# Feed-forward channel pairs on one core: weight sums beside the preceding pair, down tiles between products 2/5 and 6/7, product 7 ahead of 3, and a half tile cut at its middle

## The chip, the core and the metric

The kernel runs on one core of a Trainium2 chip. The metric is the device time of one execution in microseconds (us), taken as the median of the runs. The engines are TensorE (PE, matmuls; PEld is its weight load), VectorE (DVE), ScalarE (ACT), GpSimd (POOL) and SyncE (SP, which issues most DMAs). Each engine works through its own queue of instructions, and they meet at semaphores.

## What is computed

One layer of a hybrid decoder for 512 prompt tokens and 32 sample tokens, 1024 wide, in float32: a mixer of convolution and differential attention, cross attention, and a feed-forward part with a causal convolution. The change touches the last part above all:

```python
def causal_dwconv(x, prefix, w, b):
    width = w.shape[0]
    t = x.shape[1]
    xp = jnp.concatenate([prefix.astype(x.dtype), x], axis=1)
    y = b
    for j in range(width):
        y = y + w[j] * xp[:, j:j + t]
    return y, xp[:, -(width - 1):]

def conv_ffn(h, prefix, w_up, conv_w, conv_b, w_down):
    up = h @ w_up
    c, new_state = causal_dwconv(up, prefix, conv_w, conv_b)
    g, u = c[..., :D_FF], c[..., D_FF:]
    return (jax.nn.silu(g) * u) @ w_down, new_state
```

Here `D_FF` is 2816, so there are 22 blocks of 128 channels, each with a gate half and an up half.

## The kernel before

**Matmuls.** Activations lie with channels on the partitions and all 544 tokens in two halves of 272 columns. Each float32 operand is split in a high and a low part, and each product is three matmuls: high by high, low by high, high by low. A weight tile is 8 blocks of 128x128 (a down tile of the groups here has 4), so a tile is 8 x 3 x 2 = 48 matmuls, a down tile 24.

**Weights.** SP loads a tile into `w_raw`, a ring of four; ACT copies its high part to `w_hi` (a ring of three, L1511), DVE subtracts to make `w_lo` (L1847). A tile's first matmul waits until its `w_lo` is there (L1127). In the schedule the steps `w_hi` and `w_lo` of tile f+2 stand in the steps of tile f.

**Channels of the feed-forward part.** They come in five groups. For a plain channel i, PE runs a gate tile and an up tile. DVE then multiplies the result by the norm's factor into `up_pad` (step `up_in`, L2001 and L2002); ACT makes the first tap of the convolution (`taps`, L1769), DVE the other two (L2010, L2012); ACT applies silu and DVE multiplies gate and up halves (`gate`, L2017, L2019); ACT and DVE split the outcome into `a_hi` and `a_lo` (`act`, L1778, L2023). Beside the channels of a group stand the eight down tiles of the group before, two for each of its first four channels.

**Pairs.** The eight odd channels 5 to 19 (`PAIRED`) are done as a pair of gate and up tile by seven products of half size (step `prod`, q the pair, r the product from 1 to 7), in a Strassen-like scheme. A product is 4 x 3 = 12 matmuls. Products 1 and 2 take the loaded weights (`p_raw`, split in `p_hi` and `p_lo`, halves 0 and 1), 7 and 3 the second half of it after it was changed in place, and 5, 6, 4 take weight sums: step `sums` is four DVE additions (L2049 to L2053) that make `t_raw`, which is split into `t_hi` (ACT) and `t_lo` (DVE) by step `pair_split`. Products accumulate on each other in three PSUM banks: 6, 7 and 4 follow on 1's bank, 3 on 5's; each is read (`pair_out`) by ACT (1, 5, 6, 4) or DVE (2, 3, 7) into `y_pair` before the next adds to it. The gate half of the pair is complete with products 5, 6, 7 and 3, the up half with 1, 2 and 4. `p_lo` lies where `p_raw` lay and `t_lo` where `t_raw` lay, so the next pair's loads and sums wait until the products that read them are done.

**Order.** `make_ffn_order` writes PE's order by hand, `make_schedule` the order of steps, which every engine walks in turn, taking the parts that are its own. Around pair q (channel i), before the change, PE does: gate tile and up tile of i-1, two down tiles, products 1, 2, 5, 6, a down tile, products 3, 7, a down tile, product 4, and then the gate tile of i+1. On DVE, behind the gate tile of i-1: `up_in`, `w_lo`, `taps`, `sums`, `p_lo` half 0; behind the up tile: `up_in`, `w_lo`, `taps`, `gate`, `a_lo`; behind the first down tile `w_lo`, the addition to x (L1979) and `t_lo`. Beside the last down tile: `up_in` of the pair's gate half, `w_lo` of the next up tile, `taps`. Behind product 4: `up_in`, `taps`, `gate`, `a_lo` of the pair.

**The first half tile.** Far ahead of this, the tile (in, u, 0) of the input projection is done in two pieces, with key scores of the sample group and its new token between them (`half_tile`, L1286 to L1290); `begun` is the number of weight blocks in the first piece, 7 of 8.

Of the kernel before, what the change touches and what calls it, by code (L numbers as in the profile page):

```python
# [89 lines left out]
def make_ffn_order():  # L90

    order = []
    for g, group in enumerate(FFN_GROUPS):
        for j, i in enumerate(group):
            beside = [(f"down{g - 1}", "add", n) for n in (2 * j, 2 * j + 1)] if g and j < 4 else []
            if i in PAIRED:
                q = PAIRED.index(i)
                order += [("prod", q, r) for r in (1, 2, 5, 6)] + beside[:1]
                order += [("prod", q, r) for r in (3, 7)] + beside[1:] + [("prod", q, 4)]
            else:  # L100
                order += [("up", "gate", i), ("up", "up", i)] + beside
    return order + [(LAST_DOWN, "add", n) for n in range(KT)]
# [51 lines left out]
BY_ACT, BY_DVE = (1, 5, 6, 4), (2, 3, 7)  # L154


def make_schedule():
# [187 lines left out]
    for j, (phase, kind, n) in enumerate(FFN_ORDER):  # L345
        if phase == LAST_DOWN:
            break
        if phase == "prod":
            q, r, i = kind, n, PAIRED[kind]
            s.append(("prod", q, r))  # L350
            if r == 2:
                s.append(("pair_out", q, 1))
            if r == 5:
                s += [("pair_out", q, 2), ("pair_split", q, 1)]
            if r == 6:
                s.append(("pair_out", q, 5))
            if r == 7:
                s.append(("pair_out", q, 3))
            if r == 4:
                s += [("pair_out", q, 4), ("pair_load", q + 1), ("up_in", i, 1), ("taps", i, 1), ("gate", i), ("act", i)]  # L360
            continue
# [3 lines left out]
        if phase != "up":  # L365
            q = FFN_ORDER[j - 1][1] if FFN_ORDER[j - 1][0] == "prod" else None
            if q is None:
                s += hi + lo + [("add", f)]
                if FFN_ORDER[j - 1][0] == "up" and FFN_ORDER[j - 1][2] + 1 in PAIRED:
                    s.append(("pair_split", PAIRED.index(FFN_ORDER[j - 1][2] + 1), 2))  # L370
            elif FFN_ORDER[j - 1][2] == 6:
                s += hi + [("pair_out", q, 6)] + lo + [("add", f)]
            else:
                s += hi + [("pair_out", q, 7), ("up_in", PAIRED[q], 0)] + lo + [("taps", PAIRED[q], 0), ("add", f)]
            continue
# [8 lines left out]
        if not second and soon is not None:  # L384
            s += [("sums", soon), ("pair_split", soon, 0)]
        if second:
            s.append(("gate", i))
            if i < 4:
                s.append(("blend", i))
            s.append(("act", i))  # L390
# [128 lines left out]
def build(nc, t):  # L519
    ctx = ExitStack()  # L520
    with ctx:
# [317 lines left out]
        def _(sp):  # L839
# [83 lines left out]
            for step, uses, latest in NUMBERED:  # L923
# [38 lines left out]
                if kind == "pair_load" and arg < len(PAIRED):  # L962
                    for j, kind_col in enumerate((D_FF, 0)):
                        if arg:
                            wait_product(sp, arg - 1, (2, 7)[j])
# [138 lines left out]
        def _(pe):  # L1104
# [95 lines left out]
            def product(q, r, latest):  # L1200
# [17 lines left out]
                if r == 6:  # L1218
                    wait_pair_out(pe, q, 1)
                if r == 3:  # L1220
                    wait_pair_lo(pe, q, 1)
                    wait_pair_out(pe, q, 5)
                if r == 7:
                    wait_pair_out(pe, q, 6)
# [31 lines left out]
            for step, uses, latest in NUMBERED:  # L1256
# [29 lines left out]
                elif kind in ("tile", "half_tile") and arg not in BY_HALF:  # L1286
                    kt = TILES[arg]["kt"]
                    begun = kt - 1 if arg in HALVED else PARTS[arg]
# [205 lines left out]
        def _(act):  # L1494
# [29 lines left out]
            for step, uses, latest in NUMBERED:  # L1524
# [265 lines left out]
                elif kind == "pair_split":  # L1790
# [5 lines left out]
                    if q:  # L1796
                        wait_product(act, q - 1, (2, 7, 4)[part])
                    src, dst = (t_raw[:, :, :, :], t_hi[:, :, :, :]) if part == 2 else (p_raw[:, part, :, :], p_hi[:, part, :, :])
                    act.activation(dst, src, ACT.Copy).then_inc(sem("pair_hi"), 1)
# [24 lines left out]
        def _(dve):  # L1824
# [39 lines left out]
            for step, uses, latest in NUMBERED:  # L1864
# [115 lines left out]
                elif kind == "up_in":  # L1980
# [9 lines left out]
                    if i in PAIRED:  # L1990
                        q = PAIRED.index(i)
                        y = y_pair[:, 1 - j, :]
                        wait_pair_out(dve, q, 7)
# [397 lines left out]
```

## Time and profile before

| | |
|---|---|
| Time before, median of 3 runs | 889.99 us (888.72 to 891.05) |
| The profiled execution's own time | 890.15 us |
| Its span, first to last instruction | 888.3 us |
| PE busy | 854.2 us (96%), 6884 matmuls |
| DVE busy | 558.7 us (63%) |
| ACT busy | 365.2 us (41%) |
| POOL busy | 67.7 us (8%) |
| Granted TensorE clock, mean | 0.993 |

The span and all rows are of one profiled execution. Shares of busy time are averages over the whole span. The feed-forward part runs from about 480 us to the end; the pairs lie between about 529 and 815 us. In a row of the timeline stand the start, the length, the engine, the line of the kernel, the operation, what it writes and reads, shapes, how many were merged, and in brackets how long the engine was idle before it and who ended that. Matmuls overlap in the array, so a matmul is drawn with some 0.29 us though the next starts 0.125 us after it.

### The profile page before, as it was taken

Reading aid. Unit: us, or ns where it says so; the run is one execution under the profiler, and the core shown is the slowest. Engines: PE = TensorE matmul, PEld = TensorE weight load, DVE = VectorE, ACT = ScalarE, POOL = GpSimd, SP = SyncE. Lnnn points to the kernel's source line nnn. Section 1 sums busy time; section 2 is a strip of 40 time slices with the busy share of each in tenths; the row PEclk is TensorE's granted clock in tenths of the full one; section 3 lists DMA queues with packets and bytes.
Section 4 is the critical chain, followed back from the end, with each engine's and each line's share of the span. In section 5 each row is a group of like instructions: output and inputs, shape, how many; then the busy total and the mean of one; then the engine's idle time right before and its main releaser. Section 6 shows DMA issues by size and latency. Waiting matters only on the chain.

```text
span 888.3 us, 17354 instructions
## 1 busy us (share of the span) xinstructions
PE 854.2 (96%) x6884; PEld 801.0 (90%) x6884; DVE 558.7 (63%) x981; ACT 365.2 (41%) x652; POOL 67.7 (8%) x149
## 2 busy tenths in 40 slices
PE   6999989999999999999999998999999999999995
PEld 6988777789999999876999998999999999999994
DVE  6444236678574732465455997878678787786654
ACT  6302133365453611354334663344333343443352
POOL 2320000000000000000001220100001000000200
PEclk9999999999999999999999999999999999999998
DMA  8898679631134555498234222322223322231222
GB/s 300 264 367 287 217 281 325 245 96 48 50 97 126 172 209 182 166 361 303 65 95 131 84 60 72 104 96 75 84 72 107 96 72 84 72 128 52 91 72 101
DMA packets 50146, 131.25 MB, mean 148 GB/s; under 512 B 5939, under 2 KB 8503, under 8 KB 49810
## 3 DMA queue, kind: packets, MB, share of 16 engines
q1 hardware_dynamic: 48064, 124.40, 42.1%
q0 software_dynamic: 1712, 5.62, 1.8%
q8 instruction: 55, 0.90, 0.4%
q14 instruction: 25, 0.20, 0.1%
q10 hardware_dynamic: 290, 0.12, 0.1%
HBM read 123.12 MB, written 7.00 MB: 146 GB/s over the span
## 4 chain that ended last, share of the span: by engine, by line
PE 64%; DVE 13%; issue 4%; ACT 4%; DVEq 0%; ACTq 0%
PE proj L1160 37%; PE proj L1116 3%; PE proj L1177 2%; ACT conv L1769 2%; DVE conv L2010 2%; PE proj L1179 2%; PE proj L1178 2%; PE score L1411 2%; PE score L1244 1%; PE score L1242 1%; PE score L1243 1%; DVE t_lo L2062 1%; DVE conv L2012 1%; PE score L1377 1%; DVE up_pad L2001 1%
## 5 line engine op out<-in xcount | busy, mean ns | idle before, releaser
L1511 ACT ACTIVATE w_hi<-w_raw 128x1024 fp32r<-128x1024 f32 (+2 forms) x128 | 119.1, 931 | 130.9 <-PE proj L1160 101.3
L1160 PE MATMUL proj<-a_hi,w_hi 128*128 128x272 f32 (+1 forms) x740 | 160.6, 291 | 9.9 <-DVE w_lo L1870 6.5
L1160 PE MATMUL proj<-a_lo,w_hi 128*128 128x272 f32 (+1 forms) x740 | 158.2, 288 | 0.0
L1847 DVE TENSOR_TENSOR w_lo<-w_raw,w_hi 128x1024 fp32r<-128x1024 f32 (+2 forms) x128 | 137.0, 1070 | 33.5 <-ACT w_hi L1511 33.4
L1160 PE MATMUL proj<-a_hi,w_lo 128*128 128x272 f32 (+1 forms) x740 | 157.9, 288 | 0.0
L1160 PEld LDWEIGHTS proj<-a_hi,w_hi 128*128 128x128 f32 x740 | 118.2, 189 | 18.2 <-DVE w_lo L1870 6.5
L1160 PEld LDWEIGHTS proj<-a_lo,w_hi 128*128 128x128 f32 x740 | 118.8, 189 | 0.0
L1160 PEld LDWEIGHTS proj<-a_hi,w_lo 128*128 128x128 f32 x740 | 118.3, 189 | 0.0
L1160 PE MATMUL proj<-d_hi,w_hi 128*128 128x272 f32 x448 | 92.5, 287 | 0.0
L1160 PE MATMUL proj<-d_lo,w_hi 128*128 128x272 f32 x448 | 92.1, 287 | 0.0
L1160 PE MATMUL proj<-d_hi,w_lo 128*128 128x272 f32 x448 | 92.1, 288 | 0.0
L1769 ACT ACTIVATE conv<-up_pad,fvec 128x560 f32<-128x560 f32 x44 | 37.7, 857 | 110.2 <-DVE up_pad L2002 110.1
L1160 PEld LDWEIGHTS proj<-d_lo,w_hi 128*128 128x128 f32 x448 | 70.0, 188 | 0.0
L1160 PEld LDWEIGHTS proj<-d_hi,w_lo 128*128 128x128 f32 x448 | 69.8, 188 | 0.0
L1160 PEld LDWEIGHTS proj<-d_hi,w_hi 128*128 128x128 f32 x448 | 69.8, 188 | 0.0
L1092 POOL COPY f_state<-up_pad 128x18 f32<-128x18 f32 x44 | 30.9, 703 | 356.0 <-DVE up_pad L2002 356.0
L1177 PE MATMUL proj<-a_hi,w_hi 128*128 128x272 f32 x160 | 48.6, 304 | 0.0
L1179 PE MATMUL proj<-a_hi,w_lo 128*128 128x272 f32 x160 | 46.8, 293 | 0.0
L1178 PE MATMUL proj<-a_lo,w_hi 128*128 128x272 f32 x160 | 46.7, 292 | 0.0
L2010 DVE SCALAR_TENSOR_TENSOR conv<-up_pad,fvec,conv 128x560 f32<-128x560 f32 x44 | 35.8, 814 | 16.7 <-ACT conv L1769 16.7
L1979 DVE TENSOR_TENSOR x<-proj,x 128x544 f32<-128x544 f32 x39 | 28.1, 721 | 27.0 <-PE proj L1160 27.0
L2012 DVE SCALAR_TENSOR_TENSOR conv<-up_pad,fvec,conv 128x560 f32<-128x560 f32 x44 | 35.3, 802 | 1.6
(360 smaller groups left out, 1652.4 us busy)
## 6 DMA issues: line engine op xcount, KB each, us to landing
w_raw<-in_w_up SPq DMA_DIRECT2D x28, 512.0 KB, 3.5
w_raw<-in_w_in SPq DMA_DIRECT2D x21, 512.0 KB, 4.2
early_pages<-in_cache_k SPq DMA_DIRECT2D x32, 256.0 KB, 5.6
pages<-in_cache_v SPq DMA_DIRECT2D x32, 256.0 KB, 5.5
c_pages<-in_cache_mem_k SPq DMA_DIRECT2D x16, 512.0 KB, 6.5
c_pages<-in_cache_mem_v SPq DMA_DIRECT2D x16, 512.0 KB, 5.9
p_raw<-in_w_up SPq DMA_DIRECT2D x16, 512.0 KB, 5.0
w_raw<-in_w_down SPq DMA_DIRECT2D x32, 256.0 KB, 2.6
```

What stands on the lines that cost most here:

```text
L1092: pool.tensor_copy(f_state[:, j * FT + i, :].rearrange("p (b w) -> p b w", w=2), free_dims(pad, SEQ, [(6, 1 + DEC_BATCH), (1, 2)])).then_i ...
L1116: mm = pe.matmul(proj[part][:, rows, :], act[:, k, rows * P:(rows + 1) * P], wt.rearrange("p a b -> p (a b)"), start=(k == 0 and a == 0), ...
L1160: mm = pe.matmul(tile_banks(n)[:, half, 0:width], wt, act[:, at, half * HALF:half * HALF + width], start=(k == 0 and a == 0), stop=(k == w ...
L1177: pe.matmul(out, w_h, a_hi[:, k, cols], start=(k == 0), stop=False)
L1178: pe.matmul(out, w_h, a_lo[:, k, cols], start=False, stop=False)
L1179: mm = pe.matmul(out, w_l, a_hi[:, k, cols], start=False, stop=(k == KT - 1))
L1511: act.activation(w_hi[:, n % W_HI_RING, 0:kt, :], w_raw[:, n % W_RING, 0:kt, :], ACT.Copy).then_inc(w_hi_ready, 1)
L1769: act.activation(conv[:, j, 0:CONV], up_pad[:, j, i % 2, 0:CONV], ACT.Identity, bias=fvec[:, 6 * FT + n:6 * FT + n + 1], scale=fvec[:, n:n ...
L1847: dve.tensor_tensor(w_lo[:, n % W_RING, 0:kt, :], w_raw[:, n % W_RING, 0:kt, :], w_hi[:, n % W_HI_RING, 0:kt, :].bitcast(F32), ALU.subtrac ...
L1979: dve.tensor_tensor(held, out[:, :, 0:HALF], held, ALU.add).then_inc(tile_out[arg % 2], 1)
L2010: done(dve.scalar_tensor_tensor(out=out, in0=pad[:, 1:1 + CONV], scalar=fvec[:, 2 * FT + n:2 * FT + n + 1], in1=out, op0=ALU.mult, op1=ALU ...
L2012: dve.scalar_tensor_tensor(out=out, in0=pad[:, 2:2 + CONV], scalar=fvec[:, 4 * FT + n:4 * FT + n + 1], in1=out, op0=ALU.mult, op1=ALU.add) ...
```

## The change

PE's order around a pair becomes: products 1, 2, a down tile, products 5, 6, a down tile, products 7, 3, 4. The weight sums of pair q+1 move from the gate tile of the channel between the pairs to the steps behind product 4 of pair q (the first pair's stay); `t_hi` is made by a step of its own, `pair_hi`, behind the gate tile; `p_lo` of half 1 goes behind the addition of the first of the two down tiles. The pair's `up_in(i, 0)` goes behind product 3, its `taps(i, 0)` to the steps of product 4; the `w_lo` of the next up tile (`late`) goes behind the pair's `gate`. The `act` step of the plain channels 4 to 18 goes to the down tile behind them. The load of the second half of the next pair's weights waits for product 3 in place of 7, and DVE's copies are counted in the order 2, 7, 3. The tile (in, u, 0) is cut after 4 of its 8 blocks.

```diff
--- before.py
+++ after.py
@@ -95,8 +95,8 @@
             beside = [(f"down{g - 1}", "add", n) for n in (2 * j, 2 * j + 1)] if g and j < 4 else []
             if i in PAIRED:
                 q = PAIRED.index(i)
-                order += [("prod", q, r) for r in (1, 2, 5, 6)] + beside[:1]
-                order += [("prod", q, r) for r in (3, 7)] + beside[1:] + [("prod", q, 4)]
+                order += [("prod", q, r) for r in (1, 2)] + beside[:1] + [("prod", q, r) for r in (5, 6)]
+                order += beside[1:] + [("prod", q, r) for r in (7, 3, 4)]
             else:
                 order += [("up", "gate", i), ("up", "up", i)] + beside
     return order + [(LAST_DOWN, "add", n) for n in range(KT)]
@@ -151,7 +151,8 @@
 VALUES = range(TILE["mem", "value", 0], TILE["mem", "value", KT - 1] + 1)
 FFN_FIRST = TILE[FFN_ORDER[0]]
 PRODUCTS = [(q, r) for phase, q, r in FFN_ORDER if phase == "prod"]
-BY_ACT, BY_DVE = (1, 5, 6, 4), (2, 3, 7)
+BY_ACT, BY_DVE = (1, 5, 6, 4), (2, 7, 3)
+ACT_LATER = [i for i in range(len(FFN_GROUPS[0]), FT) if i not in PAIRED and i < FFN_GROUPS[-1][4]]
 
 
 def make_schedule():
@@ -349,29 +350,32 @@
             q, r, i = kind, n, PAIRED[kind]
             s.append(("prod", q, r))
             if r == 2:
-                s.append(("pair_out", q, 1))
-            if r == 5:
-                s += [("pair_out", q, 2), ("pair_split", q, 1)]
+                s += [("pair_out", q, 1), ("pair_out", q, 2)]
             if r == 6:
-                s.append(("pair_out", q, 5))
-            if r == 7:
-                s.append(("pair_out", q, 3))
+                s += [("pair_out", q, 5), ("pair_out", q, 6)]
+            if r == 3:
+                s += [("pair_out", q, 7), ("pair_out", q, 3), ("up_in", i, 0)]
             if r == 4:
-                s += [("pair_out", q, 4), ("pair_load", q + 1), ("up_in", i, 1), ("taps", i, 1), ("gate", i), ("act", i)]
+                s += [("taps", i, 0), ("pair_out", q, 4), ("pair_load", q + 1), ("up_in", i, 1), ("taps", i, 1), ("gate", i)]
+                s += [("w_lo", late)] + [("sums", q + 1)] * (i + 2 in PAIRED) + [("act", i)]
             continue
         f = TILE[phase, kind, n]
         hi, lo = split_next(f)
         s.append(("tile", f))
         if phase != "up":
             q = FFN_ORDER[j - 1][1] if FFN_ORDER[j - 1][0] == "prod" else None
-            if q is None:
+            if q is not None and FFN_ORDER[j - 1][2] == 6:
+                late = f + 2
+                s += hi + [("add", f)]
+            else:
                 s += hi + lo + [("add", f)]
-                if FFN_ORDER[j - 1][0] == "up" and FFN_ORDER[j - 1][2] + 1 in PAIRED:
-                    s.append(("pair_split", PAIRED.index(FFN_ORDER[j - 1][2] + 1), 2))
-            elif FFN_ORDER[j - 1][2] == 6:
-                s += hi + [("pair_out", q, 6)] + lo + [("add", f)]
-            else:
-                s += hi + [("pair_out", q, 7), ("up_in", PAIRED[q], 0)] + lo + [("taps", PAIRED[q], 0), ("add", f)]
+                if q is not None:
+                    s.append(("pair_split", q, 1))
+                if FFN_ORDER[j - 1][0] == "up":
+                    i = FFN_ORDER[j - 1][2]
+                    if i + 1 in PAIRED:
+                        s.append(("pair_split", PAIRED.index(i + 1), 2))
+                    s.append(("act", i))
             continue
         i, second = n, kind == "up"
         soon = PAIRED.index(i + 1) if i + 1 in PAIRED else None
@@ -382,12 +386,13 @@
             s.append(("blend_lo", i - 1))
         s.append(("taps", i, int(second)))
         if not second and soon is not None:
-            s += [("sums", soon), ("pair_split", soon, 0)]
+            s += [("sums", soon)] * (soon == 0) + [("pair_split", soon, 0), ("pair_hi", soon)]
         if second:
             s.append(("gate", i))
             if i < 4:
                 s.append(("blend", i))
-            s.append(("act", i))
+            if i < len(FFN_GROUPS[0]) or i not in ACT_LATER:
+                s.append(("act", i))
 
     s += [("half_tile", TILE[LAST_DOWN, "add", n]) for n in range(2)]
     for n in range(KT - 1):
@@ -962,7 +967,7 @@
                 if kind == "pair_load" and arg < len(PAIRED):
                     for j, kind_col in enumerate((D_FF, 0)):
                         if arg:
-                            wait_product(sp, arg - 1, (2, 7)[j])
+                            wait_product(sp, arg - 1, (2, 3)[j])
                         sp.dma_start(p_raw[:, j, :, :], t["w_up"][(kind_col + PAIRED[arg] * P) // P, :, :, :]
                                      ).then_inc(sem(f"slot_landed1_{j}"), 16)
                 if kind == "scale":
@@ -1217,11 +1222,11 @@
                         pe.wait_ge(sem("blend_lo"), 4)
                 if r == 6:
                     wait_pair_out(pe, q, 1)
+                if r == 7:
+                    wait_pair_lo(pe, q, 1)
+                    wait_pair_out(pe, q, 6)
                 if r == 3:
-                    wait_pair_lo(pe, q, 1)
                     wait_pair_out(pe, q, 5)
-                if r == 7:
-                    wait_pair_out(pe, q, 6)
                 if r == 4:
                     wait_pair_out(pe, q, 7)
                 out = bank[name][:, 0:HALF]
@@ -1285,7 +1290,7 @@
                     values(arg)
                 elif kind in ("tile", "half_tile") and arg not in BY_HALF:
                     kt = TILES[arg]["kt"]
-                    begun = kt - 1 if arg in HALVED else PARTS[arg]
+                    begun = PARTS[arg] if arg not in HALVED else kt // 2 if arg < FFN_FIRST else kt - 1
                     if kind == "half_tile" or begun < kt:
                         tile(arg, latest, *((0, begun) if kind == "half_tile" else (begun, kt)))
                 elif kind == "v_out":
@@ -1787,16 +1792,20 @@
                 elif kind == "blend_lo":
                     act.wait_ge(sem("blend_raw"), arg + 1)
                     act.activation(e_hi[:, arg, :, :], e_raw[:, arg, :, :], ACT.Copy).then_inc(sem("blend_hi"), 1)
-                elif kind == "pair_split":
+                elif kind == "pair_split" and step[2] < 2:
                     q, part = step[1:]
                     if part == 0:
                         act.wait_ge(sem("slot_landed1_0"), 16 * (PAGE_AREA.count(1) + q + 1))
                     else:
                         act.wait_ge(sem("sums_made"), q + 1)
                     if q:
-                        wait_product(act, q - 1, (2, 7, 4)[part])
-                    src, dst = (t_raw[:, :, :, :], t_hi[:, :, :, :]) if part == 2 else (p_raw[:, part, :, :], p_hi[:, part, :, :])
-                    act.activation(dst, src, ACT.Copy).then_inc(sem("pair_hi"), 1)
+                        wait_product(act, q - 1, (2, 3)[part])
+                    act.activation(p_hi[:, part, :, :], p_raw[:, part, :, :], ACT.Copy).then_inc(sem("pair_hi"), 1)
+                elif kind == "pair_hi":
+                    act.wait_ge(sem("sums_made"), arg + 1)
+                    if arg:
+                        wait_product(act, arg - 1, 4)
+                    act.activation(t_hi[:, :, :, :], t_raw[:, :, :, :], ACT.Copy).then_inc(sem("pair_hi"), 1)
                 elif kind == "pair_out" and step[2] in BY_ACT:
                     q, r = step[1:]
                     wait_product(act, q, r)
@@ -1990,7 +1999,7 @@
                     if i in PAIRED:
                         q = PAIRED.index(i)
                         y = y_pair[:, 1 - j, :]
-                        wait_pair_out(dve, q, 7)
+                        wait_pair_out(dve, q, 3)
                         if j:
                             wait_pair_out(dve, q, 4)
                         mine, few, taken = prompt(y), samples(y), sem("pair_scaled")
```

## Rows read from the trace of the kernel before

**Rows 1.** The page, part 1: busy us (share of the span) xinstructions of each engine.

```profile
PE 854.2 (96%) x6884; PEld 801.0 (90%) x6884; DVE 558.7 (63%) x981; ACT 365.2 (41%) x652; POOL 67.7 (8%) x149
```

**Rows 2.** Who waited for whom, 529 to 805 us: us in total, times, longest us.

```profile
PE T L1242 <- DVE t_lo L2062: 7.8, 7, 1.1
...
PE proj L1160 <- DVE w_lo L1847: 3.3, 8, 1.3
...
PE T L1242 <- issue: 1.2, 1, 1.2
```

**Rows 3.** Timeline, PE: start us, us, engine line op out<-in, shapes, xcount [idle <-releaser].

```profile
667.51 0.29 PE L1242 MATMUL score<-d_hi,t_hi 128*128 128x272 f32 x1
...
669.02 0.41 PE L1160 MATMUL proj<-d_hi,w_hi 128*128 128x272 f32 x2
...
680.98 0.41 PE L1160 MATMUL proj<-a_hi,w_hi 128*128 128x272 f32 x2
```

**Rows 4.** Timeline, PE from product 2 to product 5 of one pair.

```profile
690.40 0.29 PE L1244 MATMUL T<-d_hi,p_lo 128*128 128x272 f32 x1
...
691.80 0.39 PE L1242 MATMUL T<-e_hi,t_hi 128*128 128x272 f32 x1 [1.11 <-DVE t_lo L2062]
```

**Rows 5.** Timeline, the second down tile of that pair and its weights.

```profile
683.66 0.68 DVE L1847 TENSOR_TENSOR w_lo<-w_raw,w_hi 128x512 fp32r<-128x512 f32 x1
...
684.39 0.52 PE L1160 MATMUL proj<-a_hi,w_hi 128*128 128x272 f32 x2 [0.24 <-DVE w_lo L1847]
```

**Rows 6.** Timeline, DVE before these weights.

```profile
681.82 1.23 DVE L2062 TENSOR_TENSOR p_lo<-p_raw,p_hi 128x1024 fp32r<-128x1024 f32 x1
...
682.96 0.68 DVE L2001 TENSOR_TENSOR up_pad<-proj,rstd 128x512 f32<-128x512 f32 x1
```

**Rows 7.** Timeline, DVE and PE behind product 7, the next tile's start among them.

```profile
700.93 0.42 PE L1160 MATMUL proj<-a_hi,w_hi 128*128 128x272 f32 x2
...
701.13 0.44 DVE L2068 TENSOR_TENSOR y_pair<-score,y_pair 128x272 f32<-128x272 f32 x1 [1.08 <-PE score L1244]
...
701.71 0.69 DVE L2001 TENSOR_TENSOR up_pad<-y_pair,rstd 128x512 f32<-128x512 f32 x1
...
702.42 1.22 DVE L1847 TENSOR_TENSOR w_lo<-w_raw,w_hi 128x1024 fp32r<-128x1024 f32 x1
...
703.59 0.84 DVE L2010 SCALAR_TENSOR_TENSOR conv<-up_pad,fvec,conv 128x560 f32<-128x560 f32 x1
```

**Rows 8.** Timeline, DVE beside product 4 and the gate tile behind it.

```profile
668.04 0.80 DVE L2012 SCALAR_TENSOR_TENSOR conv<-up_pad,fvec,conv 128x560 f32<-128x560 f32 x1
...
668.76 0.72 DVE L1979 TENSOR_TENSOR x<-proj,x 128x544 f32<-128x544 f32 x1
...
669.76 0.69 DVE L2001 TENSOR_TENSOR up_pad<-y_pair,rstd 128x512 f32<-128x512 f32 x1 [0.28 <-ACT y_pair L1806]
...
671.64 0.81 DVE L2010 SCALAR_TENSOR_TENSOR conv<-up_pad,fvec,conv 128x560 f32<-128x560 f32 x1 [1.09 <-ACT conv L1769]
...
672.48 0.80 DVE L2012 SCALAR_TENSOR_TENSOR conv<-up_pad,fvec,conv 128x560 f32<-128x560 f32 x1
...
673.99 0.18 DVE L2019 TENSOR_TENSOR gated<-conv 128x32 f32<-128x32 f32 x1
```

**Rows 9.** The page, part 6: DMA issue, xcount, KB each, us to landing.

```profile
p_raw<-in_w_up SPq DMA_DIRECT2D x16, 512.0 KB, 5.0
```

**Rows 10.** Timeline, ACT and PE behind the first half tile.

```profile
119.87 0.60 ACT L1663 ACTIVATE norm_area<-score 128x512 f32<-128x512 f32 x1 [9.94 <-PE score L1356]
...
124.09 0.28 PE L1179 MATMUL proj<-a_hi,w_lo 128*128 128x272 f32 x1
...
127.03 0.83 PE L1377 MATMUL score<-k_t,q_t 64*128 64x128 f32 x4 [2.65 <-ACT more_pages L1696]
```

**Rows 11.** Stretches: us, each engine's busy us (xcount), then PEclk, DMA share, GB/s.

```profile
129.10:132.45 3.35, 3.35 (x17) 3.26 (x15) 2.77 (x6) 1.13 (x6) 0.00 (x0) 0.50 0.01 5
...
535.00:538.68 3.68, 2.36 (x18) 2.14 (x18) 3.26 (x6) 0.69 (x1) 0.67 (x2) 1.00 0.43 94
```

## The prediction

> **What bounds the kernel now.** I read the page first: TensorE (PE) is busy for 854.2 of 888.3 us [rows 1], so little more than 34 us can be won by any reordering, and only where PE stands still. Next I read who waited for whom over the stage of the pairs. Of the stops there, two kinds repeat once for each of the eight channel pairs: product 5 waits for VectorE's (DVE's) t_lo, 7.8 us in seven waits and 1.2 in an eighth that the view puts down to "issue", and a down tile waits for w_lo, 3.3 us in eight waits, the longest 1.3 [rows 2]. A product is 12 matmuls: product 4 starts at 667.51 and the gate tile behind it at 669.02, so 1.51 us; gate and up tile are 96 matmuls from 669.02 to 680.98, so 0.125 us a matmul, 5.98 us a tile, and 2.99 for a down tile of 24 [rows 3]. Against this pitch I measure the stops by starts, since the drawn ends of matmuls overlap: the last matmul of product 2 starts at 690.40 and product 5 at 691.80, which is 1.40 where 0.125 is due, so 1.27 us lost; the first matmul afterwards takes 0.39 for 0.29, another 0.10 [rows 4]. The second down tile starts at 684.39, 3.41 after the first (680.98), so 0.42 lost and 0.10 for the restart; DVE's w_lo for it began at 683.66 and took 0.68 [rows 3, 5]. DVE is the engine that feeds both stops, so the whole question is what DVE does in which order.
>
> **Why it is late now.** In the gate tile before a pair DVE makes the four weight sums, then p_lo (681.82), and only then may take the up tile's result (682.96) [rows 6], though that tile was done by 680.98. Everything behind slides, t_lo too.
>
> **Part 1: sums and t_hi earlier, product 5 one down tile later.** The sums leave the gate tile (a tensor op on 128x512 is 0.68 [rows 5], four are some 2.8 us), t_hi is made one tile earlier, and product 5 comes a down tile (2.99 us) later. t_lo was late by 1.4; it will have over 3 us to spare. The eight stops go: 8 x (1.27 + 0.10) = -11.0 us. I see no bound at which they stay: t_lo's inputs are all older. If their cover is gone they cost what they cost now.
>
> **Part 2: what the moved steps push together.** Product 7 goes ahead of 3, and 3 now stands directly before 4. The gate half of a pair (up_in(i,0)) needs product 3, so it can start only as product 4 begins; before, it ran beside a down tile. The diff puts on DVE, in this order: up_in(i,0), taps(i,0), up_in(i,1), taps(i,1), gate(i), then w_lo of the next up tile, then the sums, then a_lo. Before, that w_lo stood directly behind up_in(i,0), at 702.42, long before its tile [rows 7]. DVE works in order, so all of this chain now stands before the up tile. Counting from the start of product 4 = 0:
> - pair_out 3 begins 0.20 after the next PE work (700.93 to 701.13), and up_in follows 0.58 later (701.71): up_in(i,0) at 0.78 [rows 7].
> - From up_in to the first tap 1.88, nearly all of it waiting for ScalarE's tap (701.71 to 703.59, and 669.76 to 671.64 with nothing between) [rows 7, 8]: 2.66. Second tap 0.84 later, next step 0.72 after that (671.64 to 672.48; 668.04 to 668.76): up_in(i,1) at 4.22 [rows 8].
> - From up_in(i,1) to the small product of the gate 4.23 (669.76 to 673.99), and 0.10 on: w_lo at 8.55 [rows 8]. It takes 1.22 (702.42) [rows 7], and PE starts 0.05 after its w_lo's end (683.66 + 0.68 to 684.39) [rows 5]: 9.82.
> PE wants the up tile at 1.51 + 5.98 = 7.49. So it stands for 2.33 us, plus 0.10, after each of the eight pairs: 8 x 2.43 = +19.4 us. The bounds: each step above occurs in the same company in the trace, so I give the chain 0.3 either way, 2.4 us in all. ScalarE covers its part: its tap for the gate half would start at 1.76 and hold pair_out 4 back to about 2.6, which nobody wants before 4.22.
>
> What stands behind the late w_lo: the sums to about 12.5, a_lo, up_in of the next gate tile at 13.2 (a_lo counted like the 0.68 of a 128x512 op [rows 5]), taps, p_lo at 16.6, up_in of the up tile 1.14 later (681.82 to 682.96) [rows 6], w_lo of the second down tile 0.70 later, done at 19.1. PE, late itself, wants it at 9.82 + 0.10 + 5.98 + 2.99 = 18.9. So the small stop before the second down tile stays, near 0.3 for 0.42. For seven pairs that is -0.1 each. At the first pair the sums stay in the gate tile, and t_hi (made in front of that tile's w_hi on ScalarE) makes it 0.2 worse: -0.5 us together; bounds -3.5 (all gone) and +1.
>
> The queues: SP now holds the second p_raw load of the next pair until product 3 is done, so until about 0.2 after product 4's start. Landing takes 5.0 us [rows 9], so it is there by 5.5 and the sums come at 9.7; were they earlier, they would wait for it. The w_raw load queued behind it on SP waits for the gate tile's end at 7.5 anyway. POOL's copies keep their place behind up_in, 0.9 us after it, and hide in DVE's wait for the tap. Products 7, 3 and 4 wait for results at least a product old (pair_out 7 is done 0.65 us into product 3): nothing. The a_lo steps of the unpaired channels, p_lo of the second half and the first copies of the products move too; each has a tile or more before its reader, so they cost nothing, and at most the small stop's 0.4 if one slips.
>
> **Part 3: the first half tile.** The tile (in, u, 0) is cut at 4 of 8 weight blocks, so 18 of its 48 matmuls move behind the key scores: 18 x 0.125 = 2.25 us. ScalarE's chain for the sample group (from 119.87, with the weight split and VectorE's steps behind it) starts earlier by that; PE, which stops after 124.09 until 127.03 for it [rows 10], loses 2.25 less. PE's own work is unchanged in sum.
>
> Behind that stop the rows show the granted clock at 0.50 (1.2 GHz) from 129.10 to 132.45, with 17 matmuls in 3.35 us where 17 x 0.125 = 2.1 would do: 1.2 us [rows 11]. With 0.7 us idle instead, no fall is to be expected, since the stretch with the 1.3 us stop, 535.00 to 538.68, kept 1.00 (2.4 GHz) [rows 11]. Part 3: -2.25 - 1.2 = -3.5 us; bounds 0 (the start that is won is lost again in the next stage) and -3.5.
>
> **What a new stop does to the clock.** A stop of 1.3 to 1.5 us left the clock at full, one of 2.65 us idle was followed by a fall [rows 10, 11]. The new ones, 2.33, lie between, nearer to the second. I take half of the eight as followed by a fall. Each costs 1.2 us and saves the 0.4 of the small stop behind it (PE then comes after w_lo): 4 x 0.8 = +3.3; bounds 0 and 8 x 0.8 = 6.6.
>
> The Trainium skill's page "TensorE: Matmul & The Clock Gate", section "Why this matters for your kernels", ties a throughput drop to idle gaps longer than any in this trace; the row here has a fall after 2.65 us, so the measurement decides that a shorter gap can be enough. By the page no new stop would bring a fall, and the sum would be the first rival's.
>
> **The sum.** Against the profiled execution's own 890.15 us (span 888.3 and 1.85 around it; the median is 889.99, 0.16 less): -11.0 - 0.5 - 3.5 + 19.4 = +4.4, and +3.3 for the clock: +7.7, so 897.8, about 898.
>
> **The rivals.**
> - The stops come but the clock holds: 890.15 + 4.4 = 894.5. For it: the two stretches with shorter stops at full clock. Against: the one long stop [rows 11].
> - On the other side: the chain between product 3 and the late w_lo is shorter than added up, so that the up tile hardly waits. Its place is DVE's two idle waits for ScalarE's first tap, 1.09 each [rows 8]: were both gone, the stop would be 0.15, and the time 890.15 - 15.0 + 2.0 = 877. Without falls the gains and losses are equal where the stop is 15.0 / 8 - 0.10 = 1.78, that is where the chain of 9.82 is 0.55 shorter; from there on the kernel is faster. Against it: the wait for the tap shows in both halves alike, and ScalarE has nothing queued that could start sooner.
> - The chain is some 0.4 to 0.8 shorter by small savings: within 887.5 to 892.5.
> - The change doesn't do what it says: t_lo is late all the same, because sums and t_hi are held by something new (the p_raw load). Then -11.0 is missing: about 909. The 3 us to spare speak against it.
>
> **How the numbers follow.** Forecast, stops with some falls (895.5 to 903.5): 0.45. Stops without falls: 0.28. A much shorter chain, faster: 0.12. Somewhat shorter, no change: 0.10. t_lo late: 0.05. The range reaches down to no falls with the chain's and the small stop's bounds (894.5 - 2.4 - 2.6 = 889.5) and up to all eight falls with the chain's bound (894.5 + 6.6 + 2.4 = 903.5). A measurement tells about 0.3% (2.7 us) from no change: faster 0.12, same 0.12, slower 0.76, some of the second case falling into "same" where several bounds meet.
>
> **What the profile would show.** Right: no idle before product 5; eight stops of about 2.3 us before up tiles, released by DVE's w_lo, which starts some 8.5 us after product 4; some stretches behind them at clock 0.5; the stop at 124 to 127 down to about 0.5. Wrong: up tiles without a stop, or t_lo still named as a releaser.

## The result and the profile after

The changed kernel takes 895.21 us (median of 8, 893.62 to 897.65) against 889.69 us (median of 8, 886.89 to 891.05) for the kernel before on the same chip: a ratio of 1.0068, 95% interval 1.0051 to 1.0086. It is slower, by 5.5 us. Its profiled execution took 895.95 us, with a span of 894.1; the one of before took 890.15 with 888.3, so the profile has +5.8 to explain.

The page after, span and part 1, answers [rows 1]; below it a group of the page's part 5, the first matmuls of the up tiles (busy us, mean ns of one, idle us just before and what ended it).

```profile
span 894.1 us, 17354 instructions
PE 856.5 (96%) x6884; PEld 804.2 (90%) x6884; DVE 555.7 (62%) x981; ACT 364.4 (41%) x652; POOL 60.7 (7%) x149
...
L1165 PE MATMUL proj<-d_hi,w_hi 128*128 128x272 f32 x448 | 95.2, 294 | 17.2 <-DVE w_lo L1856 17.2
```

PE still has 96%, and 2.3 us more busy time than before with the same 6884 matmuls. What changed shows in the waits. After, who waited for whom from 529 to 815 us, which answers [rows 2] (the stage begins 4.4 us earlier). The eight waits are seven before up tiles and one before the first pair's second down tile; the eighth up tile's lies behind this stretch:

```profile
PE proj L1165 <- DVE w_lo L1856: 16.5, 8, 2.1
```

Product 5's eight waits for t_lo are gone. In their place stand stops of up to 2.1 us of idle time for w_lo. The timeline shows where. DVE and PE from product 3 of one pair to the up tile behind it (start us, us, engine line op out<-in, shapes, xcount, [idle before <-releaser]); this answers [rows 7] and [rows 8]:

```profile
665.32 0.29 PE L1247 MATMUL score<-d_hi,t_hi 128*128 128x272 f32 x1
...
665.52 0.44 DVE L2077 TENSOR_TENSOR y_pair<-T,y_pair 128x272 f32<-128x272 f32 x1 [1.04 <-PE T L1249]
...
666.09 0.69 DVE L2010 TENSOR_TENSOR up_pad<-y_pair,rstd 128x512 f32<-128x512 f32 x1
...
667.97 0.80 DVE L2019 SCALAR_TENSOR_TENSOR conv<-up_pad,fvec,conv 128x560 f32<-128x560 f32 x1 [1.08 <-ACT conv L1774]
...
671.40 0.80 DVE L2019 SCALAR_TENSOR_TENSOR conv<-up_pad,fvec,conv 128x560 f32<-128x560 f32 x1 [1.08 <-ACT conv L1774]
...
673.85 1.22 DVE L1856 TENSOR_TENSOR w_lo<-w_raw,w_hi 128x1024 fp32r<-128x1024 f32 x1
...
672.57 0.41 PE L1165 MATMUL proj<-d_hi,w_lo 128*128 128x272 f32 x2
...
675.12 0.69 PE L1165 MATMUL proj<-d_hi,w_hi 128*128 128x272 f32 x2 [2.14 <-DVE w_lo L1856]
```

Product 4 starts at 665.32. DVE takes the copy of product 3 at +0.20, the gate half at +0.77, its first tap at +2.65 (1.08 of that idle, for ScalarE's tap), the up half's first tap at +6.08, and reaches w_lo at +8.53. PE restarts at +9.80. Its last matmul before that started at 672.69, so start to start is 2.43 where 0.125 is due: 2.31 us lost. All eight up tiles behind a pair show 2.43.

Stretches behind the first, second and fourth of these stops, which answer [rows 11] (us, busy us and xcount of PE, PEld, DVE, ACT, POOL, then PEclk, DMA share, GB/s):

```profile
562.70:566.00 3.30, 3.30 (x17) 3.30 (x16) 3.23 (x7) 0.00 (x0) 0.00 (x0) 0.50 0.00 0
600.70:604.00 3.30, 3.30 (x26) 3.30 (x27) 3.23 (x6) 0.00 (x0) 0.00 (x0) 1.00 0.00 1
675.35:678.65 3.30, 3.30 (x16) 3.30 (x16) 3.23 (x6) 0.00 (x0) 0.00 (x0) 0.50 0.00 0
```

Behind the first, fourth and seventh stop the granted clock is 0.50 (1.2 GHz) for a stretch, behind the others it stays at 1.00 (2.4 GHz). The starts of the up tiles price such a fall; four of them in a row:

```profile
562.16 0.51 PE L1165 MATMUL proj<-d_hi,w_hi 128*128 128x272 f32 x2 [2.15 <-DVE w_lo L1856]
...
600.65 0.52 PE L1165 MATMUL proj<-d_hi,w_hi 128*128 128x272 f32 x2 [2.15 <-DVE w_lo L1856]
...
713.62 0.51 PE L1165 MATMUL proj<-d_hi,w_hi 128*128 128x272 f32 x2 [2.15 <-DVE w_lo L1856]
...
750.75 0.52 PE L1165 MATMUL proj<-d_hi,w_hi 128*128 128x272 f32 x2 [2.14 <-DVE w_lo L1856]
```

From the first to the second, with a fall, 38.49 us; from the fifth (713.62) to the sixth (750.75), without one, 37.13. Of the seven such distances the three with a fall are 38.49 to 38.51 and three of the others 37.11 to 37.13 (37.36 in the third pair), so a fall costs some 1.37. Before, a pair took 36.42 (669.02 [rows 3] back to 632.60).

The first half tile: PE's stop behind it, 2.65 us idle in [rows 10], is down to this:

```profile
123.84 0.37 PE L1382 MATMUL score<-k_t,q_t 64*128 64x128 f32 x1 [0.35 <-ACT more_pages L1701]
```

No stretch at clock 0.50 follows it.

By starts alone, the profile's +5.8 is: eight stops before up tiles 8 x 2.31 = +18.5; the eight stops before product 5, 1.26 to 1.31 each, -10.2; the small stops before the second down tile -2.1 (the first pair's +0.1; in six pairs 0.41 lost before and 0.09 now, which is hidden where a fall stands ahead of it and then counts in the fall's price; in the third 0.65 and some 0.3); three falls 3 x 1.37 = +4.1; and 4.4 earlier at the first matmul of the output projection (235.78 to 231.42), 0.4 of it there from the first matmul of the program on. That makes +5.9.

### The profile page after: what moved, and what is told of

It reads as the page before. It is cut to its first block, busy times and chain, and to the rows that moved or that the text cites. A ratio compares the mean times of both kernels' runs of the same rounds, so it can differ in the third digit from the quotient of the medians.

```text
span 894.1 us, 17354 instructions
## 1 busy us (share of the span) xinstructions
PE 856.5 (96%) x6884; PEld 804.2 (90%) x6884; DVE 555.7 (62%) x981; ACT 364.4 (41%) x652; POOL 60.7 (7%) x149
## 4 chain that ended last, share of the span: by engine, by line
PE 73%; DVE 6%; issue 3%; ACT 2%; DMA 1%; SPq 0%; DVEq 0%; ACTq 0%
PE proj L1165 47%; PE proj L1121 3%; PE proj L1182 2%; PE score L1416 2%; PE proj L1184 2%; PE proj L1183 2%; ACT conv L1774 2%; DVE conv L2019 1%; PE T L1249 1%; PE score L1249 1%; PE score L1248 1%; PE score L1247 1%; PE T L1248 1%; PE T L1247 1%; DVE w_lo L1856 1%
## 5 line engine op out<-in xcount | busy, mean ns | idle before, releaser
L1165 PE MATMUL proj<-d_hi,w_hi 128*128 128x272 f32 x448 | 95.2, 294 | 17.2 <-DVE w_lo L1856 17.2
L1165 PE MATMUL proj<-d_lo,w_hi 128*128 128x272 f32 x448 | 94.0, 292 | 0.0
L1165 PEld LDWEIGHTS proj<-d_hi,w_hi 128*128 128x128 f32 x448 | 71.6, 193 | 18.9 <-DVE w_lo L1856 18.9
L1165 PEld LDWEIGHTS proj<-d_lo,w_hi 128*128 128x128 f32 x448 | 72.0, 193 | 0.0
L1165 PEld LDWEIGHTS proj<-d_hi,w_lo 128*128 128x128 f32 x448 | 71.6, 193 | 0.0
L1097 POOL COPY f_state<-up_pad 128x18 f32<-128x18 f32 x44 | 24.1, 547 | 373.2 <-DVE up_pad L2011 373.2
```

Of the source, the lines that this page charges most:

```text
L1097: pool.tensor_copy(f_state[:, j * FT + i, :].rearrange("p (b w) -> p b w", w=2), free_dims(pad, SEQ, [(6, 1 + DEC_BATCH), (1, 2)])).then_i ...
L1165: mm = pe.matmul(tile_banks(n)[:, half, 0:width], wt, act[:, at, half * HALF:half * HALF + width], start=(k == 0 and a == 0), stop=(k == w ...
```

## The experiments

Theory A: DVE's chain in order sets the end of each pair, from product 3's end through taps, gate, w_lo, weight sums and a_lo to the w_lo of the second down tile. The stop before the up tile is only the first place where PE meets it, so whatever is taken out or put into the chain moves PE, and whatever is put off behind the first stop comes back at the second down tile. Theory B, in its forms, takes one place for the cause: the late w_lo alone, the sums, or another engine. Each ratio is to the kernel before on the same chip, 889.57 us for e1 to e4 and 889.92 for e5 to e8.

**e1: the late w_lo back beside the down tile ahead of product 7.** There DVE stood idle.

```diff
-                s += [("w_lo", late)] + [("sums", q + 1)] * (i + 2 in PAIRED) + [("act", i)]
+                s += [("sums", q + 1)] * (i + 2 in PAIRED) + [("act", i)]
...
-                late = f + 2
-                s += hi + [("add", f)]
+                s += hi + lo + [("add", f)]
```

> The changed kernel with one step put back: w_lo of the next up tile is made beside the down tile ahead of product 7, not behind the pair's gate. Theory A (DVE's whole chain from product 3 to the weights of the second down tile, some 18.9 us after product 4's start, sets the time; the stop before the up tile is only its first place): the eight stops of 2.3 us vanish, but with w_lo's 1.15 us less in the chain the second down tile's w_lo is ready at about 17.7 where PE now asks for it at 16.5, so seven stops of 1.2 to 1.4 appear there; no fall of the clock behind 1.3 us. Per pair 2.41 + 0.17 become about 1.4, so 895.2 - 8.1 - 2.4 (the last pair has no tile behind) - 4.1 (three falls) = about 881. Theory B (the up tile's stop is all there is): 895.2 - 19.3 - 4.1 = about 872, with no stop over 0.5 us at the second down tile.

Measured: 881.35 us (881.21 to 881.62), ratio to the kernel before 0.9898 [0.9882, 0.9915]. The stop before the up tile is gone, and PE waits at the second down tile instead. Its waits from 529 to 830 us, and the timeline of one pair:

```profile
PE proj L1164 <- DVE w_lo L1855: 10.0, 8, 1.5
...
671.91 0.72 DVE L2031 TENSOR_TENSOR a_lo<-gated,a_hi 128x544 fp32r<-128x544 f32 x1
...
674.41 0.80 DVE L2018 SCALAR_TENSOR_TENSOR conv<-up_pad,fvec,conv 128x560 f32<-128x560 f32 x1 [0.49 <-ACT conv L1773]
...
675.97 1.22 DVE L2070 TENSOR_TENSOR p_lo<-p_raw,p_hi 128x1024 fp32r<-128x1024 f32 x1
677.11 0.68 DVE L2009 TENSOR_TENSOR up_pad<-proj,rstd 128x512 f32<-128x512 f32 x1
...
677.80 0.68 DVE L1855 TENSOR_TENSOR w_lo<-w_raw,w_hi 128x512 fp32r<-128x512 f32 x1
...
678.54 0.52 PE L1164 MATMUL proj<-a_hi,w_hi 128*128 128x272 f32 x2 [1.18 <-DVE w_lo L1855]
```

Eight stops, 1.46 to 1.74 start to start, and no fall of the clock. DVE does not pause between a_lo and this w_lo but for 0.49 at a tap. So the late w_lo was the releaser, not the whole cause: of the chain only its 1.2 us left. A's number was 881, B's 872.

**e2: the late w_lo ahead of the gate.**

```diff
-                s += [..., ("up_in", i, 1), ("taps", i, 1), ("gate", i)]
-                s += [("w_lo", late)] + [("sums", q + 1)] * (i + 2 in PAIRED) + [("act", i)]
+                s += [..., ("up_in", i, 1), ("taps", i, 1), ("w_lo", late)]
+                s += [("gate", i)] + [("sums", q + 1)] * (i + 2 in PAIRED) + [("act", i)]
```

> The changed kernel with w_lo of the next up tile moved ahead of the pair's gate on DVE, 0.9 us earlier in the same chain. By the added-up chain the second tap ends 7.66 after product 4's start, w_lo 8.9, so the up tile's stop shrinks from 2.31 to 1.4 in all eight pairs. Theory A (the chain's total up to the second down tile counts, and w_lo only changes place in it): 0.9 comes back as a stop before the second down tile in seven pairs, so only the clock's falls go (none behind 1.4 us): 895.2 - 4.1 - 0.9 = about 890. Theory B (only the up tile's stop counts): 895.2 - 7.2 - 4.1 = about 884, no stop before the second down tile.

Measured: 889.96 us (888.72 to 891.40, ten runs), ratio 0.9998 [0.9988, 1.0007]. Waits from 529 to 830 us, and the two stops of one pair:

```profile
PE proj L1165 <- DVE w_lo L1856: 15.9, 16, 1.4
...
674.11 0.52 PE L1165 MATMUL proj<-d_hi,w_hi 128*128 128x272 f32 x2 [1.25 <-DVE w_lo L1856]
...
683.97 0.52 PE L1165 MATMUL proj<-a_hi,w_hi 128*128 128x272 f32 x2 [0.61 <-DVE w_lo L1856]
```

The stop before the up tile is 1.53 for 2.43, start to start: shorter by the 0.9 that the gate's steps take. Before the second down tile it is 0.88 to 1.11 for some 0.2. The work was put off behind the first stop, and of the 0.9 that PE won there it lost all but 0.2 behind it: up tiles lie 36.93 apart for 37.13. Seven times 0.2, and the whole 0.9 in the last pair, which has no second down tile behind it, are some 2.3 us. No stretch is at 0.50 here, so the three falls' 4.1 are gone as well: 6.4 in all. The medians differ by 5.2, the profiled executions by 4.6; the one of e2 reaches the pairs 1.8 us later (536.00 for 534.19), and 4.6 and 1.8 are the 6.4.

**e7: the sums ahead of the late w_lo,** which makes the first stop longer by the sums.

```diff
-                s += [("w_lo", late)] + [("sums", q + 1)] * (i + 2 in PAIRED) + [("act", i)]
+                s += [("sums", q + 1)] * (i + 2 in PAIRED) + [("w_lo", late), ("act", i)]
```

> The changed kernel with the sums ahead of the late w_lo on DVE, so that the up tile's stop becomes 2.3 + 2.66 = 5.0 us in seven pairs and stays 2.3 in the last. Theory A (chain on DVE unchanged in length up to the second down tile, whose small stop of 0.17 goes): +7 x 2.5 = +17.4. Clock: behind a stop of 5 us I expect a fall each time, so 7 or 8 falls for 3, at 1.4 us each: 895.2 + 17.4 + 6.3 = about 919. If falls are as rare as behind 2.3 us (3 of 8): about 913.

Measured: 920.33 us (two runs), ratio 1.0335 [1.0309, 1.036]. The seven stops that have sums ahead of them are 5.08 start to start, the last is 2.43. Waits from 529 to 855 us, and stretches behind the fourth and behind the last stop:

```profile
PE proj L1165 <- DVE w_lo L1856: 37.2, 9, 4.8
...
689.40:692.70 3.30, 3.30 (x15) 3.30 (x16) 2.78 (x6) 1.96 (x3) 0.67 (x2) 0.50 0.00 0
850.95:854.25 3.30, 3.30 (x26) 3.30 (x27) 3.27 (x6) 2.23 (x3) 1.21 (x2) 1.00 0.13 47
```

Seven stops of 5.08, seven falls; the last stop of 2.43 has none. The sums' 2.65 us show whole in the stop, seven times, 18.6 us, and four falls more at 1.37 make 5.5: together 24.1. The profiled executions differ by 24.4, the medians by 25.1. Behind the first two stops the clock stays low longer (0.50 still in 566.50:569.80, with the restart at 564.59; behind the fourth, restarted at 689.26, it is 1.00 in 692.80:696.10).

**e5: the sums of every pair back in the gate tile.**

```diff
-                s += [("w_lo", late)] + [("sums", q + 1)] * (i + 2 in PAIRED) + [("act", i)]
+                s += [("w_lo", late), ("act", i)]
...
-            s += [("sums", soon)] * (soon == 0) + [("pair_split", soon, 0), ("pair_hi", soon)]
+            s += [("sums", soon), ("pair_split", soon, 0), ("pair_hi", soon)]
```

> The changed kernel with the weight sums of every pair back in the gate tile behind taps, as before; PE's order and all else as changed. Theory A: what took the stop before product 5 away is product 5's place one down tile later, and the sums stand behind the late w_lo in either place, so nothing much changes: up tiles still stop for 2.3 us, no stop before product 5, and the second down tile's stop grows by some 0.2 to 0.3 us since ScalarE's t_hi now waits for the sums ahead of that tile's w_hi: 896 to 897. Rival (moving the sums is what freed product 5): its stop of 1.3 us comes back in seven pairs, 895.2 + 9.6 = about 905.

Measured: 895.77 us (892.80 to 897.41, seven runs), ratio 1.006 [1.0039, 1.008]: no difference from the changed kernel's 1.0068 [1.0051, 1.0086] can be told. Waits from 529 to 830 us, then DVE's t_lo and the start of product 5 of one pair:

```profile
PE proj L1165 <- DVE w_lo L1856: 19.5, 13, 2.1
...
690.64 1.75 DVE L2071 TENSOR_TENSOR t_lo<-t_raw,t_hi 128x1536 fp32r<-128x1536 f32 x1
...
695.82 0.29 PE L1247 MATMUL T<-e_hi,t_hi 128*128 128x272 f32 x1
```

No row for t_lo. So the sums' move was not needed to free product 5. What e5 keeps is both t_hi's earlier step and product 5's place one down tile later, and no run parts these two. The rows tell that t_lo is done 3.43 us before product 5 starts, a little more than the down tile's 2.99: by that reckoning t_hi's earlier step would just have done alone here, while in e4 and e8, with a margin of 2.71, the later place is needed. The sums' move is worth only the small stop: 0.5 start to start before the second down tile in four pairs here, which the changed kernel does not show. Whether the sums stand in the steps behind product 4 or beside the gate tile, they are in the same chain between the late w_lo and the second down tile's.

**e3: the half tile's old cut, the rest as changed.**

```diff
-                    begun = PARTS[arg] if arg not in HALVED else kt // 2 if arg < FFN_FIRST else kt - 1
+                    begun = PARTS[arg] if arg not in HALVED else kt - 1
```

> The changed kernel with the tile (in, u, 0) cut after 7 of its 8 blocks again. My step: PE's stop near 124 us comes back with 2.6 us, and the clock's fall behind it: +3.5 to +4.0, so 898.7 to 899.2. Rival (the start that is won is lost again in the attention stage, which is fed by DMA): within 1 us of 895.2.

Measured: 897.62 us (897.10 to 900.42), ratio 1.0091 [1.0068, 1.0113]. The stop is back, and the fall behind it, as in [rows 10] and [rows 11]:

```profile
126.36 0.83 PE L1382 MATMUL score<-k_t,q_t 64*128 64x128 f32 x4 [2.65 <-ACT more_pages L1701]
...
127.55:130.85 3.30, 3.30 (x17) 3.30 (x16) 2.63 (x12) 1.25 (x7) 0.00 (x0) 0.50 0.06 25
```

The output projection begins 3.0 us later than in the changed kernel (234.40 for 231.42). The median is only 2.4 longer, and the profiled execution only 1.55 (897.50 for 895.95), but in it two of the eight later stops were followed by a fall, for three: with that fall's 1.4 it is 2.9, in line with the 3.0. The two ratios' intervals overlap, so it is the rows more than the time that show it.

**e6: the kernel before with the new cut alone.**

```diff
-                    begun = kt - 1 if arg in HALVED else PARTS[arg]
+                    begun = PARTS[arg] if arg not in HALVED else kt // 2 if arg < FFN_FIRST else kt - 1
```

> The kernel before with the first half tile cut at 4 of 8 blocks, nothing else. My step gave -3.5; putting the old cut back on the changed kernel cost 2.4 in the median. If the stop near 124 us shrinks from 2.7 to 0.5 and the fall of the clock behind it goes, -3.0 to -3.9: 885.7 to 886.6. If only the stop counts and the fall is not always there in the kernel before, -2.2: about 887.4. If the start is lost again later: 889.6.

Measured: 885.28 us (884.79 to 886.67) against 889.92 on that chip, ratio 0.9946 [0.9925, 0.9967], that is 2.9 to 6.7 us less. The stop is as in the changed kernel:

```profile
124.42 0.72 PE L1377 MATMUL score<-k_t,q_t 64*128 64x128 f32 x3 [0.35 <-ACT more_pages L1696]
```

So the cut is a gain by itself, of 3.0 (e3) to 4.6 us (this median), and what the rest of the change does is a loss of some 8.5 to 10.

**e4: e1, and half 0 of p_lo behind the up tile's up_in and w_lo on DVE,** to take another 1.2 us out of the chain to the second down tile.

```diff
+        if second and i + 1 in PAIRED:
+            s.append(("pair_low", PAIRED.index(i + 1), 0))
...
-                elif kind == "pair_split":
+                elif kind == "pair_low" or kind == "pair_split" and step[2]:
```

> As the kernel with w_lo put back ahead of product 7, and DVE's p_lo of the next pair's first half moved behind the up tile's up_in and the second down tile's w_lo. Theory A: this takes p_lo's 1.15 us out of the chain to the second down tile too, so its weights are ready at about 16.6 where PE asks at 16.5: no stop over 0.3 us there, none before up tiles, none before product 5. Per pair about 34.8 us where the changed kernel has 37.1 and 38.5: 895.2 - 19.3 - 4.1 = 870 to 873. Rival (ScalarE's t_hi and p_hi, which stand ahead of the second down tile's w_hi, are the next bound): a stop of about 1 us stays at that tile, about 879.

Measured: 877.37 us (876.39 to 879.31), ratio 0.9862 [0.9844, 0.9879]: between the two, nearer to the rival. Waits from 529 to 830 us, then ACT, DVE and PE around the second down tile of one pair:

```profile
PE proj L1166 <- DVE w_lo L1857: 6.2, 8, 1.5
...
671.17 1.04 ACT L1804 ACTIVATE p_hi<-p_raw 128x1024 fp32r<-128x1024 f32 x1
672.12 1.47 ACT L1809 ACTIVATE t_hi<-t_raw 128x1536 fp32r<-128x1536 f32 x1
673.50 0.61 ACT L1517 ACTIVATE w_hi<-w_raw 128x512 fp32r<-128x512 f32 x1
...
674.14 0.69 DVE L1857 TENSOR_TENSOR w_lo<-w_raw,w_hi 128x512 fp32r<-128x512 f32 x1 [0.50 <-ACT w_hi L1517]
...
674.89 0.39 PE L1166 MATMUL proj<-a_hi,w_hi 128*128 128x272 f32 x1 [0.65 <-DVE w_lo L1857]
```

Now DVE itself waits 0.50: the w_hi that it needs stands on ACT behind p_hi and t_hi. PE's idle time before this tile fell from 1.18 in e1 to 0.65, not to nothing: first one engine's order was the limit, then the other's.

**e8: e4, and ACT's t_hi behind the second down tile's w_hi.**

```diff
-        s += hi + [("up_in", i, int(second))] + lo
+        s += hi + ([("pair_hi", PAIRED.index(i + 1))] if second and i + 1 in PAIRED else []) + [("up_in", i, int(second))] + lo
...
-            s += [("sums", soon)] * (soon == 0) + [("pair_split", soon, 0), ("pair_hi", soon)]
+            s += [("sums", soon)] * (soon == 0) + [("pair_split", soon, 0)]
```

> As the kernel with w_lo ahead of product 7 and p_lo late (877.4), and ScalarE's t_hi moved behind the w_hi of the second down tile, because there DVE's w_lo for that tile waited 0.50 us for w_hi, behind p_hi and t_hi. Theory A: that wait goes, the stop before the second down tile shrinks from 0.80 to about 0.2 in seven pairs: 877.4 - 4 = 873 to 874. Rival (VectorE's order alone sets that stop): no change, 877.

Measured: 872.52 us (871.51 to 873.89), ratio 0.9799 [0.9776, 0.9821], better than both kernels. Its page, and its waits from 529 to 830 us:

```profile
span 870.9 us, 17354 instructions
PE 851.0 (98%) x6884; PEld 800.3 (92%) x6884; DVE 554.5 (64%) x981; ACT 363.5 (42%) x652; POOL 68.7 (8%) x149
...
PE proj L1166 <- DVE w_lo L1857: 0.3, 1, 0.3
```

The stops are gone, the first pair's too, which had been there in the kernel before; by starts some 0.2 us are left before the second down tile (0.4 in the third pair), as forecast. DVE's busy time is nearly the same as after (554.5 for 555.7 us): nothing was made cheaper, three steps changed their places.

## Why the prediction was right

The median came out at 895.21, 2.8 us under the forecast of 898.0: in the range of 889.5 to 903.5, and 0.3 below the likeliest case's own range. The side, slower, and the mechanism were right. The profiled execution's 895.95 is 1.9 under the sum of 897.8, and three terms make up most of that: the small stop 1.6 lower than forecast, the start 0.9 lower (-4.4 for -3.5), the clock 0.8 higher. So part of the closeness is luck: one error stands against the others. The range was summed unevenly too: its lower end takes 2.6 for the small stop where the stop's own bound, -3.5 less the -0.5 in the sum, gives 3.0 (889.1 for 889.5), and its upper end leaves out the small stop's +1 and a half tile that gains nothing. The result is far from both ends.

**Part 2, the stop before the up tile: right in place, releaser and size.** The chain was forecast with w_lo at 8.55 and PE's restart at 9.82 after product 4's start; the rows have 8.53 and 9.80, and a stop of 2.31 for 2.33, eight times. The rival of a much shorter chain is refuted at the place that it named: both waits for ScalarE's tap are 1.08 in the rows, as before.

**Part 1, t_lo: the term was right, one reason was not needed.** -10.2 by starts and -0.8 for the restarts is the -11.0 forecast. t_lo is done 3.27 to 4.44 us before product 5 starts, over 3 as forecast. The prediction gave three reasons together: sums earlier, t_hi earlier, product 5 later. e5 puts the sums back and product 5 still doesn't wait; the other two were not tried apart.

**The small stop before the second down tile: mis-sized.** Forecast -0.5, measured -2.1. The step is the chain behind the late w_lo, forecast done at 19.1 where PE wants it at 18.9. One pair without a fall ahead of it (product 4 at 703.81, timeline of PE and DVE after, which answers [rows 5] and [rows 6]):

```profile
703.81 0.29 PE L1247 MATMUL score<-d_hi,t_hi 128*128 128x272 f32 x1
...
719.69 0.41 PE L1165 MATMUL proj<-a_hi,w_hi 128*128 128x272 f32 x2
...
722.77 0.52 PE L1165 MATMUL proj<-a_hi,w_hi 128*128 128x272 f32 x2
...
713.49 0.68 DVE L2058 TENSOR_TENSOR t_raw<-p_raw 128x512 f32<-128x512 f32 x1
...
716.14 0.72 DVE L2032 TENSOR_TENSOR a_lo<-gated,a_hi 128x544 fp32r<-128x544 f32 x1
716.78 0.68 DVE L2010 TENSOR_TENSOR up_pad<-proj,rstd 128x512 f32<-128x512 f32 x1
...
722.03 0.69 DVE L1856 TENSOR_TENSOR w_lo<-w_raw,w_hi 128x512 fp32r<-128x512 f32 x1
```

PE wants the tile 2.99 after 719.69, at 18.87 after product 4's start; w_lo is done at 18.91, 0.2 earlier than added up (the four sums take 2.65, forecast to 12.5 from 9.77, and up_in comes at 12.97 for 13.2). What stays is 0.09 for the 0.3 forecast, in seven pairs. A stop that is the difference of two sums of nearly 19 us could not be given to 0.2; the bounds, -3.5 to +1, held it. e2 shows how near the edge it stands: with 0.9 us less of a stop ahead of it, it grows by 0.7.

**The clock: about right in sum, by two errors.** Four falls at 0.8 were forecast, +3.3; there are three at 1.37, +4.1. The price was taken as 1.2 less 0.4 saved at the small stop; that stop is nearly gone, so only its 0.09 is saved, and a fall costs some 0.25 more than the one read at 129 us. In e5, where the small stop is there, a pair with a fall is 38.39 to 38.51 us and one without 37.45, a price of about 1.0. The number three is that of one execution: the mean granted clock is 0.992 in the four runs of 893.62 to 894.70 us, 0.990 in the three of 895.72 to 896.08, the profiled one among them, and 0.988 in the one of 897.65, so the others seem to have had one fewer or one more. The rule of the Trainium skill's page "TensorE: Matmul & The Clock Gate", section "Why this matters for your kernels", which ties a drop to idle gaps longer than the new stops, would have had no falls and 894.5. The rows disagree: three falls here behind 2.14 us of idle time, and one behind 2.65 in e3. In time the two cases lie only 3.5 us apart, and the median of 895.21 is nearer to 894.5 than to 898.0; it is the stretches at 0.50, not the time, that tell them apart.

**Part 3, the half tile: right within what runs tell.** -3.5 forecast; a gain of 3.0 by e3's start of the next stage, 4.0 by the changed kernel's (4.4 less the 0.4 from the program's start), 4.6 by e6's median with an interval of 2.9 to 6.7. Both halves of it, the stop and the fall behind it, come and go with the cut. The bound that the gain would be lost in the next stage did not come true.

**The queues, costed at nothing:** no wait for p_raw, for POOL's copies or for the products' results appears among PE's waits of the stage, which hold w_lo alone, and no DMA among DVE's.

What was left open: what decides that one stop of 2.43 is followed by a fall and another is not. In the profiled executions of the changed kernel, e3, e5 and e7 it was 8 of 25, in changing places.

## What to carry to other kernels

A stop names the last step that came late, not the length of the queue behind it: before a step is moved, add up the whole in-order chain of the feeding engine to the next tiles as well, since a step put off behind one stop comes back at the next (e2), and one moved into time in which that engine stood idle gives back its own length and no more (e1: 1.2 of a stop of 2.3). When a chain has been cut by one engine's order, look at once for the other engine that feeds it (e4, e8). Try a local gain such as the half tile's cut alone, since a change of several parts can hide it.

## What the runs showed of the hardware

Stops of 2.43 us start to start (2.14 idle) left TensorE's granted clock at full 17 times in 25 and were followed by a stretch at 0.50 in 8; stops of 1.46 to 1.74 (e1) and 1.53 (e2) were followed by none, stops of 5.08 (e7) by one seven times in seven. One such stretch costs 1.4 us where matmuls are dense. The number of falls seems to differ from one execution to the next of the same kernel: the changed kernel's eight runs spread over 4.0 us and fall into three groups by their mean granted clock, 0.992, 0.990 and 0.988, the lower the slower; only the profiled one's falls were counted. Not all spread is of this kind: e1's four runs, with no fall in the profiled one, lie within 0.4 us, but e4's four, with none either, over 2.9 at 0.995 to 0.996.
